# Output-projection units of the SSD branch one to a head, the memory keys in the attention's tail, the memory values behind the attention's projection

### Which function is being tuned?

```python
# mixer: y_ssd from the SSD scan; o from differential attention (8 heads, two softmaxes each)
w = p[:, :, 0] - lam * p[:, :, 1]
o = einsum('bhqk,bkhe->bqhe', w, v)
o = o * rsqrt(mean(o * o, -1) + EPS)
y_attn = o * subln_w * (1.0 - lambda_init)
x = x + concatenate([y_ssd, y_attn], -1) @ w_out      # two halves: w_out[:1024] and w_out[1024:]
...
# cross attention over the memory
mem_n = rms_norm(mem, norm_mem_w)
q = rms_norm(x, norm_cross_w) @ w_cq
k = mem_n @ w_ck
v = mem_n @ w_cv
x = x + softmax(q @ k.T * scale) @ v @ w_co
```

### Which lines change?

- Heads 0 to 6 run one whole SSD unit ahead of the transposes (a table `FILL` says which), and head 0 a second one behind its scores; no half units remain.
- The memory is loaded before head 0 (ScalarE waits for it there), squared and summed in heads 0 to 3, its statistic is taken in head 4 and 5, and it is loaded again in head 6 for `m_hi` and `m_lo`, which are made in head 7.
- `ck` is made in pairs of units with one reading for two: pairs 0 and 1 in round 8, pair 2 in rounds 9 and behind, pair 3 ahead of `mix_attn`.
- `cv` follows `mix_attn`, in four column groups of 256 (24 matmuls of 256 columns for each unit, where there were 12 of 512), each read by ScalarE.
- The weight stream is reordered to match; buffers are moved.

```diff
-    ("xbc", 16), ("z", 8), ("q", 8), ("k", 8), ("v", 8), ("mix_ssd", 8), ("mix_attn", 8),
-    ("ck", 8), ("cv", 8), ("cq", 8), ("co", 8),
+    ("xbc", 16), ("z", 8), ("q", 8), ("k", 8), ("v", 8), ("mix_ssd", 8),
+    ("ck", 8), ("mix_attn", 8), ("cv", 8), ("cq", 8), ("co", 8),
...
+        FILL = {(0, 0): ("ssd", 0), (0, 1): ("ssd", 1), (1, 0): ("ssd", 2), (2, 0): ("ssd", 3), (3, 0): ("ssd", 4),
+                (4, 0): ("ssd", 5), (5, 0): ("ssd", 6), (6, 0): ("ssd", 7), (8, 0): ("ck", 0), (8, 1): ("ck", 1)}
...
# TensorE
                 if h < AH:
                     for n in range(3):
                         score(h, n // 2, n % 2)
-                if h < AH - 1:
-                    ssd_half(h, 0)
-                elif h == AH:
-                    ssd_half(AH - 1, 0)
-                    ssd_half(AH - 1, 1)
+                fill(h, 0)
                 if 0 < h <= AH:
                     turn(h - 1)
                 if h < AH:
                     for n in range(3, 8):
                         score(h, n // 2, n % 2)
-                    if h < AH - 1:
-                        ssd_half(h, 1)
+                if h == 6:
+                    m_rows()
+                fill(h, 1)
                 if 0 < h <= AH:
                     values(h - 1)
+                if h == AH + 1:
+                    ck_pair(2, (0,))
                 if h > 1:
                     head_stat(h - 2)
+                if h == 4:
+                    m_stat()
+            ck_pair(2, (1,))
             pe.wait_ge(sem("o_col"), 1)
...
+            ck_pair(3)
+            pe.wait_ge(tile_free, TILE0["mix_attn"])
             tiles("mix_attn", lambda k: (o_hi[:, k, :], o_lo[:, k, :]), DC, 4, peel=1, banks=4, together=3,
                   ready=head_ready)
...
-            tiles("ck", lambda k: (m_hi[:, k, :], m_lo[:, k, :]), DC, 4, peel=1, n=ML,
-                  ready=lambda k: pe.wait_ge(sem("m_lo"), k + 1),
-                  hooks=(((0, 7), m_stat), ((1, 7), m_rows)))
-            for g in range(2):
-                token_group("cv", g, (m_hi, m_lo), MT, 16 + 2 * g)
+            for n in range(8):
+                if n == 6:
+                    pe.wait_ge(sem("cv_read"), 2)
+                cv_unit("cv", n, bank[4 + n // 2 % 3])
...
# ScalarE
+            act.dma_start(m_T[:, :, :], memT.rearrange("(m p) s -> p m s", p=P)).then_inc(sem("m_in"), 16)
+            act.wait_ge(sem("m_in"), 16)
...
+                if h == AH - 1:
+                    act.wait_ge(sem("m_in"), 32)
+                    for m in range(DC):
+                        nc.scalar.activation(m_hi[:, m, :], m_T2[:, m, :], ACT.Copy, scale=col("norm_mem_w", m))\
+                          .then_inc(sem("m_hi"), 1)
...
# VectorE, in the loop over heads
                 if h > 0:
                     combine(h - 1)
+                fill(h, 0)
...
-                if h != AH - 1:
-                    m = min(h, AH - 1)
-                    dve.wait_ge(unit_done, UNIT0["mix_ssd"] + m + 1)
-                    nc.vector.tensor_tensor(x[:, m, :], bank[1][:, :], x[:, m, :], ALU.add).then_inc(tile_free, 1)
...
-            residual_stage("mix_attn", "norm_cross_w", 1, 1.0, "n_cross", body=8, peel=1, beside=memory_tile,
-                           banks=4)
+            residual_stage("mix_attn", "norm_cross_w", 1, 1.0, "n_cross", body=8, peel=1, banks=4)
```

More of the change, by code:

```diff
@@ L61 @@
 TILES = {"ffn1_in": 2 * FC, "ffn1_out": 8, "xbc": 16, "q": 8, "k": 8, "mix_ssd": 8, "mix_attn": 8,
-         "ck": 8, "cq": 8, "co": 8, "ffn2_in": 2 * FC, "ffn2_out": 8, "qk2": 8, "conv2": 12,
+         "ck": 4, "cq": 8, "co": 8, "ffn2_in": 2 * FC, "ffn2_out": 8, "qk2": 8, "conv2": 12,
          "gates2": 16, "branch2": 16, "o2": 8, "up_a": HC, "down_a": 8, "up_b": HC, "down_b": 8,
@@ L256, in build @@
         lam = in_gx("lam", 31.75, [8])
-        o_nrm = in_gx("o_nrm", 0, [2, S])
+        o_nrm = in_gx("o_nrm", 4, [2, S])
         o_un = at("o_un", 0, [AH, S])
@@ L266, in build @@
         brow = at("brow", 87, [BIAS_W + 1])
[L268 to L274, removed]
+        m_T = at("m_T", 8, [DC, ML])
+        m_hi = at("m_hi", 16, [DC, ML], F32R)
+        m_lo = at("m_lo", 24, [DC, ML], F32R)
+        kx_T = at("kx_T", 32, [DC, ML])
+        vx = at("vx", 40, [MT, D])
+        m_T2 = at("m_T2", 40, [DC, ML])
+        px = at("px", 16, [4, ML])
+        pxT = at("pxT", 20, [MT, S])
         qx_T = at("qx_T", 48, [DC, S])
@@ L277, in build @@
         ox_lo = at("ox_lo", 80, [DC, S], F32R)
-        m_sum = at("m_sum", 40, [ML])
-        m_row = at("m_row", 41, [ML])
-        m_sq = at("m_sq", 42, [ML])
+        m_sum = in_gx("m_sum", 0, [ML])
+        m_row = in_gx("m_row", 1, [ML])
+        m_sq = in_gx("m_sq", 2, [ML])
         q2_T = at("q2_T", 0, [4, S])
@@ L645, in _, with ssd_unit @@
             pe.wait_ge(tile_free, TILE0["mix_ssd"])
[L647 to L653, removed]
-                                  k == 0, k == DC - 1)
-                if half == 1:
-                    mm.then_inc(unit_done, 1)
+            def ssd_unit(n):
+                pe.wait_ge(unit_lo, UNIT0["mix_ssd"] + n + 1)
+                pe.wait_ge(tile_free, TILE0["mix_ssd"] + n)
+                if n == 6:
+                    pe.wait_ge(sem("m_root"), 1)
+                for k in range(DC):
+                    if n == 0:
+                        pe.wait_ge(sem("ys_lo"), k + 1)
+                    mm = products((UNIT0["mix_ssd"] + n) % RING, k, bank[1][:, :], (ys_hi[:, k, :], ys_lo[:, k, :]),
+                                  k == 0, k == DC - 1)
+                mm.then_inc(unit_done, 1)
@@ new lines, in ck_pair @@
+            def ck_pair(n, halves=(0, 1)):
+                if 0 in halves:
+                    pe.wait_ge(tile_free, TILE0["ck"] + n)
+                if n == 0:
+                    pe.wait_ge(sem("m_rowed"), 2)
+                for e in halves:
+                    u = 2 * n + e
+                    pe.wait_ge(unit_lo, UNIT0["ck"] + u + 1)
+                    for k in range(DC):
+                        if u == 0:
+                            pe.wait_ge(sem("m_lo"), k + 1)
+                        mm = products((UNIT0["ck"] + u) % RING, k, bank[1][:, e * ML:(e + 1) * ML],
+                                      (m_hi[:, k, :], m_lo[:, k, :]), k == 0, k == DC - 1)
+                    mm.then_inc(unit_done, 1)
@@ new lines, in cv_unit @@
+            def cv_unit(stage, u, dst):
+                U = UNIT0[stage] + u
+                pe.wait_ge(unit_lo, U + 1)
+                for kk in range(DC // 2):
+                    k = u % 2 * (DC // 2) + kk
+                    rh = w_hi[:, U % RING, kk * 256:(kk + 1) * 256]
+                    rl = w_lo[:, U % RING, kk * 256:(kk + 1) * 256]
+                    for t in range(MT):
+                        a = [m[:, k, t * P:(t + 1) * P] for m in (m_hi, m_lo)]
+                        o = dst[:, t * 256:(t + 1) * 256]
+                        nc.tensor.matmul(o, a[0], rh, start=(k == 0 and t == 0), stop=False, skip_group_check=True)
+                        nc.tensor.matmul(o, a[1], rh, start=False, stop=False, skip_group_check=True)
+                        mm = nc.tensor.matmul(o, a[0], rl, start=False, stop=(k == DC - 1), skip_group_check=True)
+                mm.then_inc(unit_done, 1)
@@ new lines, in fill, with m_stat @@
+            def fill(h, slot):
+                kind, n = FILL.get((h, slot), (None, 0))
+                if kind == "ssd":
+                    ssd_unit(n)
+                elif kind == "ck":
+                    ck_pair(n)
+            def m_stat():
+                pe.wait_ge(sem("m_sum"), DC + 1)
+                pe.wait_ge(tile_free, TILE0["mix_ssd"] + 6)
+                for t in range(MT):
+                    mm = nc.tensor.matmul(bank[1][:, t:t + 1], m_sum[:, t * P:(t + 1) * P], ones[:, 0:1],
+                                          start=True, stop=True)
+                mm.then_inc(sem("m_stat"), 1)
@@ L658, in score, with m_rows @@
+            def m_rows():
+                pe.wait_ge(sem("m_col"), 1)
+                pe.wait_ge(tile_free, TILE0["ck"])
+                for t in range(MT):
+                    mm = nc.tensor.matmul(bank[1][:, t * P:(t + 1) * P], m_rstd[:, t:t + 1].to_broadcast([P, P]),
+                                          ident, start=True, stop=True)
+                mm.then_inc(sem("m_rowed"), 1)
             def score(h, i, c):
@@ L733, in _ @@
                 factor_row(h)
+            ck_pair(3)
+            pe.wait_ge(tile_free, TILE0["mix_attn"])
             tiles("mix_attn", lambda k: (o_hi[:, k, :], o_lo[:, k, :]), DC, 4, peel=1, banks=4, together=3,
                   ready=head_ready)
[L736 to L748, removed]
-            tiles("ck", lambda k: (m_hi[:, k, :], m_lo[:, k, :]), DC, 4, peel=1, n=ML,
-                  ready=lambda k: pe.wait_ge(sem("m_lo"), k + 1),
-                  hooks=(((0, 7), m_stat), ((1, 7), m_rows)))
-            for g in range(2):
```

(103 more changed lines are left out.)

### What does the profiler show before the change?

How to read it: one execution, slowest core, us unless ns; L and a number is a source line. 1 busy time by engine, 2 the same in 40 slices (tenths; PEclk the granted TensorE clock), 3 DMA queues, 4 the chain that set the end, 5 groups by cost and what they waited for, 6 DMA issues and landing times.

```text
span 2283.3 us, 27733 instructions
## 1 busy us (share of the span) xinstructions
PE 2174.2 (95%) x9940; PEld 1767.6 (77%) x9940; DVE 905.3 (40%) x1469; ACT 774.2 (34%) x1170; POOL 910.3 (40%) x384
## 2 busy tenths in 40 slices
PE   7999999999988989898999999999999979999988
PEld 6888888778876657776888888887677868888876
DVE  4222212855822656124322222208763467013126
ACT  4222222234414434423332323325544333223223
POOL 4444443443142112732444444443333445444444
PEclk9999999999999999999999999999999999999999
DMA  6233332222122112421233333322222313333331
GB/s 218 93 100 96 101 105 87 89 83 68 52 88 75 56 33 82 151 82 38 92 101 93 99 101 99 99 96 68 65 74 65 104 53 102 104 99 101 94 109 46
DMA packets 58906, 203.41 MB, mean 89 GB/s; under 512 B 6296, under 2 KB 7704, under 8 KB 58824
## 3 DMA queue, kind: packets, MB, share of 16 engines
q1 hardware_dynamic: 53568, 192.96, 27.0%
q10 hardware_dynamic: 5256, 9.30, 1.2%
HBM read 200.12 MB, written 4.74 MB: 90 GB/s over the span
## 4 chain that ended last, share of the span: by engine, by line
PE 52%; issue 30%; POOL 12%; DVE 5%; ACT 1%; POOLq 0%; DVEq 0%; ACTq 0%
PE bank L421 16%; PE bank L423 16%; PE bank L422 16%; POOL w_lo L387 12%; DVE stick_sum L1814 1%; DVE pn_t L1870 1%; DVE gx_lo L1383 1%; PE bank L781 1%; DVE x L1872 1%; PE bank L842 1%; PE bank L483 0%; PE bank L485 0%; PE bank L484 0%; PE bank L840 0%; DVE stick_sum L1809 0%
## 5 line engine op out<-in xcount | busy, mean ns | idle before, releaser
L387 POOL TENSOR_TENSOR w_lo<-w_raw,w_hi 128x1024 fp32r<-128x1024 f32 x364 | 885.1, 2434 | 1322.5 <-ACT w_hi L951 1322.0
L421 PE MATMUL bank<-gx_hi,w_hi 128*128 128x512 f32 x1696 | 671.0, 396 | 44.6 <-DVE gx_lo L1383 13.5
L423 PE MATMUL bank<-gx_hi,w_lo 128*128 128x512 f32 x1696 | 663.4, 391 | 0.0
L422 PE MATMUL bank<-gx_lo,w_hi 128*128 128x512 f32 x1696 | 663.3, 391 | 0.0
L951 ACT CAST w_hi<-w_raw 128x1024 fp32r<-128x1024 f32 x364 | 378.9, 1045 | 394.5 <-PE bank L423 353.4
L421 PEld LDWEIGHTS bank<-gx_hi,w_hi 128*128 128x128 f32 x1696 | 320.4, 189 | 123.6 <-issue 41.2
L423 PEld LDWEIGHTS bank<-gx_hi,w_lo 128*128 128x128 f32 x1696 | 320.2, 189 | 67.9
L422 PEld LDWEIGHTS bank<-gx_lo,w_hi 128*128 128x128 f32 x1696 | 320.8, 189 | 64.9
L421 PE MATMUL bank<-ff_hi,w_hi 128*128 128x512 f32 x352 | 136.9, 389 | 0.0
L422 PE MATMUL bank<-ff_lo,w_hi 128*128 128x512 f32 x352 | 136.9, 389 | 0.0
L423 PE MATMUL bank<-ff_hi,w_lo 128*128 128x512 f32 x352 | 136.9, 389 | 0.0
(11 more groups left out here) (324 smaller groups left out, 2766.4 us busy)
## 6 DMA issues: line engine op xcount, KB each, us to landing
w_raw<-wstream SPq DMA_DIRECT2D x364, 512.0 KB, 3.5
bias_spread<-bias_rows ACTq DMA_DIRECT2D x1, 2560.0 KB
x<-xT ACTq DMA_DIRECT2D x2, 1024.0 KB, 10.3
outT<-ple_o SPq DMA_DIRECT2D x8, 256.0 KB, 2.0
square<-bias_spread ACTq DMA_DIRECT2D x4, 256.0 KB, 2.7
rfin_row<-bias_spread ACTq DMA_DIRECT2D x4, 256.0 KB, 2.6
m_T<-memT ACTq DMA_DIRECT2D x1, 1024.0 KB, 5.5
p_T<-pT ACTq DMA_DIRECT2D x1, 512.0 KB, 3.9
```

The costliest lines, as they stand in the source:

```text
L387: nc.gpsimd.tensor_tensor(w_lo[:, s, :], w_raw[:, s, :], w_hi[:, s, :].bitcast(F32), ALU.subtract).then_inc(unit_lo, 1)
L421: nc.tensor.matmul(dst, hi, rhs[0], start=first, stop=False)
L422: nc.tensor.matmul(dst, hi, rhs[1], start=False, stop=False)
L423: return nc.tensor.matmul(dst, lo, rhs[0], start=False, stop=last)
```

### What were the times without the change?

| what | value |
|---|---|
| the profiled execution, its own time | 2285.15 us |
| its span | 2283.3 us |
| TensorE busy (all matmuls) | 2174.2 us, 95% |
| VectorE, ScalarE, GpSimd busy | 905.3, 774.2, 910.3 us |
| mean granted TensorE clock | 0.989 |
| transposes of heads 0, 3, 6 and 7 start at | 741.43, 786.64, 832.04, 849.86 us |
| wait of the transposes of head 6 for VectorE's `prob` (no SSD half before them) | 4.31 us |
| granted clock, 829 to 844 us | 0.66 |
| waits behind the last transposes (`w_T` L1678, `o_sq` L1169, `o_rstd` L1686) | 1.11, 0.78, 0.94 us |
| first matmul of `mix_attn`, of `ck` | 862.69, 911.98 us |
| a matmul of 512 columns starts after the one before it (792.61, 792.84) | 0.23 us |
| a matmul of 256 columns (912.20, 912.32) | 0.12 us |
| in `ck`, TensorE waits for VectorE's `kx_T` L1412 | 1.27 us |

### What did the forecast say?

TensorE, busy nearly throughout, was taken as the bound. Gains of 13.5 us, less 1.8 for the heads and 1 for narrower matmuls, plus 1 for head 0, gave near 12 us: 2277 us, with 2270 to 2285 us 8 times in 10.

### Did it help?

About level: a run takes 0.22% more time than it did.

The changed kernel takes 2293.15 us (median of 19 runs, 2289.06 to 2297.62) against 2288.55 us before (19 runs, 2285.25 to 2291.39): the ratio is 1.0022, with a 95% interval of 1.0015 to 1.0028. It is slower by about 5 us, where 12 us less had been forecast. The profiled execution took 2297.35 us, near the upper end of its runs, so its trace shows more of the loss than the median does.

The account below looks back on a forecast made before the run.

Parts of the forecast that it names:

- rhythm of the heads: Heads: whole unit delays transposes 1.3 us, values start 1.0 us earlier; some six heads grow about 0.3 us each, 1.8 us.
- The seam: Between attention's projection and memory keys: waits of 2.7 and 4.3 us and about 2.5 us of half clock go, 9.5 us.
- the attention's tail: Around the last transposes and keys: the 1.3 us first-key-tile wait goes; keys cover waits of 1.1, 0.8 and 0.9 us.
- the narrower matmuls: In the memory values: 24 matmuls at 0.12 us instead of 12 at 0.23 us, eight times, cost 1 us.
- head 0's second unit: In head 0: a second unit hides the head's own gaps, worth about 1 us.
- The clock: Head 7, left without a filler, keeps its 4.31 us wait and low clock; the main sum charges no clock loss elsewhere.
- The slower outcome: Heads: no filler, VectorE's additions before biased copies; waits over 2 us longer, clock falls, 18 us lost, 2295 us; slower 0.05.

### Why was the prediction wrong?

The main cause of the 5 us loss is the new rhythm of the heads, a whole SSD unit in front of each head's transposes and none behind its scores, with ScalarE's rounding moved forward. It costs 14 us and so takes back more than the 9 us that the rest of the change gains. With the half units and the late rounding put back and all else of the change kept, the kernel took 2279.16 us, against 2293.15 us as changed and 2288 us before. Of the 14 us, 10.1 us come with the whole units (2289.25 us with the late rounding alone put back), and some 7 of those 10 are TensorE's clock (2282.07 us with the open wait filled); the remaining 3.9 us or so come with ScalarE's early rounding. The size of that last part is less sure than its mechanism, as the two kernels were not timed side by side and their intervals against before, 1.0015 to 1.0028 and 0.9997 to 1.0016, just touch.

Point by point:

- **The seam** was forecast to give back 9.5 us of waits and half clock, and the attention's tail some 4 us. This held: the changed kernel has one wait of 0.8 us from the last keys to the queries. With only the rhythm put back, the time from the transposes of head 7 to the first matmul of the queries fell from 117.8 to 98.8 us. Some 6.0 us of that is the first pair of key units, moved ahead of those transposes, and the 13.1 us left are as forecast (13.5 for waits and clock, less 1 for the narrower matmuls).
- **What the rest of the change costs in the rounds** was put at nothing, and that kernel is 9 us faster than before, not 13.5. Between the two traced executions, 6.0 us apart, three losses are seen. Two rounds, in which the memory's statistic and norm are squeezed in, took 16.81 and 16.52 us instead of 15.1 us. The round between heads 6 and 7 took 20.88 us instead of 17.82 us, of which 2.07 us is a wait for the combination of head 7: it took 6.21 us instead of 1.94 us, beside GpSimd's split of the first two key units. And the 1 us forecast for head 0's second unit is not seen: from the first score to head 0's transposes it took 22.70 instead of 16.38 us, 6.3 us more for a unit of 5.7 us.
- **The rhythm of the heads** is the step that failed. It was forecast to cost about 0.3 us in each of six heads, 1.8 us in all, since a whole unit holds the transposes up by 1.3 us and the missing half lets the values start 1.0 us sooner. As the length of the chain at full clock this was right: with the late rounding and the open wait filled, two plain rounds took 15.42 and 15.44 us against 15.12 us before. But two prices stood outside that sum, the clock and ScalarE's order, and the rhythm cost 14 us.
- **The clock.** The forecast kept the low clock to head 7. It took the values to start when the copies of the transposes end, at 792.51 us, and the half unit to be taken away started behind the scores at 790.63 us, so the wait that would open was there to be read, 1.9 us long; it was counted as time saved and not as a risk to the clock. Taking the half unit from behind the scores did open a wait of 1.86 us, and behind it, with whole units and the late rounding, TensorE was granted 1.2 GHz in five of six rounds: the values took 4.11 instead of 2.42 us and rounds 17.12 instead of 15.42 us. Seven matmuls that compute nothing of use, put into that wait, made the kernel 7 us faster (2289.25 to 2282.07 us), and that shows it. In the traced execution of the changed kernel the clock fell in three of six rounds, and twice it stayed low far into the SSD unit that follows; why it stayed low longer there is not shown. The rounds took 15.69, 17.91, 16.43, 22.12, 20.29 and 14.24 us. Of the 16.1 us by which they grew, some 11 are what the three low ones have above the 16.43 us of a round at full clock (0.9 us of it the matmuls of the memory's statistic). The other 5 are six rounds longer by 1.3 us at full clock, 7.9 us, less the half unit, some 2.8 us, that now stands ahead of them.
- **ScalarE's order** was not looked at as a cost. The forecast took the wait in front of the transposes as given by VectorE's work, 1.94 us for its two-input operations, and moved only TensorE's work around it. The change also moved ScalarE's rounding in front of its wait for the transposes, and that set GpSimd's split going at 798.92 us, just as those operations began: 4.08 us instead of 1.94 us. The kernel before with nothing but this order changed took 2312.65 us, 24.6 us more: the wait in front of the transposes grew from 1.35 to 3.44 us, and the clock fell behind it. The whole unit hides most of it, since TensorE has work until 802 us; with halves it costs 20.4 us (2299.58 against 2279.16 us).
- **The slower outcome** was named, with no filler behind the scores and the clock falling in the heads, and its 2295 us is near the 2293.15 us measured; but it got one chance in twenty. Part of its cause, VectorE's additions, was wrong: in the changed kernel they run beside the transposes (802.77 to 803.45 us) and no wait is put down to them. And its size is near by luck: it set six heads at 3 us, 18 us, against a gain of 12 us, where 14 us stand against 9 us and part of the 14 is ScalarE's order.

The two parts of the rhythm are not independent. With the rounding early, whole units are 6.4 us better than halves (2293.15 against 2299.58 us); with the rounding late they are 10.1 us worse. Whoever compares the two with the early rounding left in place takes the whole units for an improvement.

The Trainium skill bears on both. "TensorE: Matmul & The Clock Gate", part 1, says that a gate passes all or half of the clock pulses according to how busy TensorE has been recently. The filled wait agrees: with more matmuls in the same 1.9 us the granted clock from 770 to 773 us, where the values run, is 1.00 instead of 0.72. "SBUF — State Buffer", section "Who interferes with whom", says that a VectorE instruction with two inputs in SBUF contends with a GpSimd instruction that reads SBUF, and that the one that comes second is blocked and not slowed. The traces agree: the second of four operations took 2568 ns instead of 478, while GpSimd's took 2.40 us as it does alone, and the one-input operations in front and the biased copies from PSUM kept their times.

What stays open: how much of the whole units' cost is left once the clock is given back. The kernel with the wait filled is still 2.9 us above the one with halves (2282.07 against 2279.16 us). The longer chain would give 6 x 0.3 = 1.8 us of it. Between the two traced executions, 2.1 us apart, 1.3 us lie between the first score and the transposes of head 6 (117.6 against 116.3 us), and the rest was not told apart. Not tried were a filler in round 7, where TensorE waits 4.3 us or more in every one of these kernels, and a later rounding of the first two key units, which still run into the combination of head 7 (6.2 us instead of 1.94 us) in every kernel with the change.

### What carries over to other kernels?

Where an engine is already busy nearly all of the time, work is worth as much as the wait that it fills. Before moving a filler, list both waits, the one that it will fill and the one that it leaves open, and price the open one with the clock behind it, not only with its length. And when a reordering touches the instruction that starts a third engine, look at what that engine will then run beside: here a cast moved by some 7 us within its round doubled VectorE's critical step.

### What did the runs show of the hardware?

- Waits of 1.86 to 1.92 us, behind a string of short 64-row matmuls, were followed by half speed five times in five with the late rounding and three times in five in the changed kernel. Waits of 1.35 us, behind full 128x512 matmuls, were not (clock 1.00 from 736 to 829 us in the kernel before). The length alone does not tell them apart: a wait of 1.15 us, behind matmuls of one column and of 64 rows, was followed by half speed too. Extra matmuls in the wait of 1.86 us cost nothing and saved 1.7 us a round.
- An instruction that is blocked by another engine shows as busy, not as waiting: the 256-wide operation shows 2568 ns. It is found by comparing shapes, since the 512-wide one beside it takes 739 ns; a mean over the line, or a list of waits, hides it.
- What a collision costs depends on what TensorE has in front of the result: the same 2.1 us in a round cost about 4 us in the whole kernel behind whole units and 20 to 25 us behind halves, where the clock falls behind most of the longer waits.
